# Cross attention's query projection: from float32 products to three passes of rounded halves, with the high weight halves in the buffer of the cached values

### What is the reference?

```python
def cross_attention(h, mem_k, mem_v, w_cq, g_cq, w_co):
    B, L, _ = h.shape
    q = rmsnorm((h @ w_cq).reshape(B, L, X_HEADS, X_HEAD_DIM), g_cq)
    s = jnp.einsum('blhd,bmhd->bhlm', q, mem_k, preferred_element_type=jnp.float32) * X_HEAD_DIM ** -0.5
    p = jax.nn.softmax(s, axis=-1)
    o = jnp.einsum('bhlm,bmhd->blhd', p.astype(mem_v.dtype), mem_v).reshape(B, L, X_WIDTH)
    return o @ w_co

def decoder_stack(x, mem_kv, fox_past, sb_past, pool_prefix, conv_prefix, W):
    for layer in range(DEPTH):
        h = rmsnorm(x, W['norm_mix'][layer])
        ...
        x = x + y
        x = x + cross_attention(rmsnorm(x, W['norm_cross'][layer]), *mem_kv[layer],
                                W['w_cq'][layer], W['g_cq'][layer], W['w_co'][layer])
        h = rmsnorm(x, W['norm_ffn'][layer])
        ...
```

### Which lines change?

The queries are made in three passes. The high weight pieces of `w_cq` go to `big`, columns 4096 to 8191, which is the place of `vC`; the low pieces overwrite the slot. The low tokens of the prompt go to `h`, those of the samples to `PT`. ScalarE makes the two high weight pieces and all high tokens; VectorE makes low weight piece 0 and all low tokens; GpSimd makes low weight piece 1, between the norms of tile 1 and tile 2. SyncE loads the cached values only after the last query tile (`wait_group("z", "cq", l, 2)`), and the output weights before them.

```diff
@@ -340,6 +340,9 @@
 
         wo_hi = [[big_r[:, o_ + q * PIECE:o_ + (q + 1) * PIECE] for q in range(2)] for o_ in (0, 8192)]
         sample_hl = big_r[:, 14336:14336 + KD * 2 * NSAMP].rearrange("p (c h t) -> p c h t", c=KD, h=2)
+        cq_hi = [big_r[:, 4096 + q * PIECE:4096 + (q + 1) * PIECE] for q in range(2)]
+        cross_lo = h_r[:, 0:KD * SEQ].rearrange("p (k t) -> p k t", k=KD)
+        cross_sample_lo = PT_r[:, 0:KD * NSAMP].rearrange("p (k t) -> p k t", k=KD)
         wo_low = [big[:, 15360 + HALF * hf:15360 + HALF * (hf + 1)] for hf in range(2)]
 
         moe_x = [t[:, 0:1024].rearrange("p (k c) -> p k c", k=KD) for t in (hT_r, rounded("kM"))]
@@ -901,12 +904,30 @@
 
             def cross_attention(l):
                 stage = 2 * l + 1
-                w = slot(("cq", l)).rearrange("p (k n) -> p k n", k=KD)
-                wait_hT(3 * l + 1, range(2))
+                w = [[p_.rearrange("p (k n) -> p k n", k=KD // 2) for p_ in (cq_hi[q], lo_piece(("cq", l), q))]
+                     for q in range(2)]
+
+                def query_tile(t):
+                    cols = slice(t * P, t * P + ROWS[t])
+                    tokens_lo = cross_lo[:, :, cols] if t < 2 else cross_sample_lo
+                    b = open_bank("z", "cq", l, t)
+                    for xa, wa in ((0, 0), (1, 0), (0, 1)):
+                        for q in range(2):
+                            if xa == 1:
+                                pe.wait_ge(*taken("tc", 3 * l + 1, t, q))
+                            elif wa == 1:
+                                pe.wait_ge(*lo_ready(("cq", l), q))
+                            else:
+                                pe.wait_ge(*at("w_hi", "cq", l, q))
+                                pe.wait_ge(*at("x_hi", "cq", l, t, q))
+                            for k in range(4 * q, 4 * q + 4):
+                                ins = mm(bank[b][0:ROWS[t], :], tokens_lo[:, k, :] if xa else xs_hi[:, k, cols],
+                                         w[q][wa][:, k - 4 * q, :], start=(xa, wa, k) == (0, 0, 0),
+                                         stop=(wa, k) == (1, KD - 1))
+                    ins.then_inc(full[b], 1)
+
                 for t in range(TILES):
-                    if t == 2:
-                        wait_hT(3 * l + 1, (2,))
-                    token_product(("z", "cq", l, t), hT, w, KD, t)
+                    query_tile(t)
                     if t == 0:
                         tokens_to_channels(3 * l + 1, 2)
                     if t:
@@ -1514,9 +1535,9 @@
                 value_loads(st, 1)
                 for j in range(4):
                     key_load(st + 1, 0, j)
-                wait_group("os", l, 3)
+                stream_load(first + (4 if l == 0 else 3))
+                wait_group("z", "cq", l, 2)
                 value_loads(st + 1, 0)
-                stream_load(first + (4 if l == 0 else 3))
                 for j in range(4, 8):
                     key_load(st + 1, 0, j)
                 for j in range(8):
@@ -1659,8 +1680,8 @@
                 pool.wait_ge(*at("new_keys" if UNITS[u][0:2] == ("k", 1) else "unit", u))
                 pool.dma_start(dst, unit_rows(u)).then_inc(*sets(f"u_out{u % 2}", u, by=16))
 
-            def norm_power(j):
-                for t in range(TILES):
+            def norm_power(j, tiles=range(TILES)):
+                for t in tiles:
                     r = ROWS[t]
                     pool.wait_ge(*at("n_ss", j, t))
                     ts(n_ms[0:r, t:t + 1], n_ss[0:r, t:t + 1], 1.0 / D, EPS, ALU.mult, ALU.add) \
@@ -1752,7 +1773,11 @@
             for l in range(2):
                 after_group("ss", l, 3)
                 gain_load(3 * l + 1)
-                norm_power(3 * l + 1)
+                norm_power(3 * l + 1, range(2))
+                pool.wait_ge(*at("w_hi", "cq", l, 1))
+                tt(lo_piece(("cq", l), 1), raw_piece(("cq", l), 1), cq_hi[1].bitcast(F32), ALU.subtract) \
+                    .then_inc(*sets("w_lo_pool", "cq", l, 1))
+                norm_power(3 * l + 1, (2,))
                 nc.gpsimd.memset(qbd[:, 0:2048], 0.0).then_inc(*sets("qbd0", 2 * l + 1))
                 for t in range(TILES):
                     unit_power(UNIT["cq", l, t])
@@ -1866,6 +1891,20 @@
                     b = take("tc", j, t, 0)
                     copy(hT[:, 0:4, t * P:t * P + ROWS[t]],
                          bank[b][:, :].rearrange("p (k c) -> p k c", k=4)[:, :, 0:ROWS[t]]).then_inc(free[b], 1)
+
+            def cross_tokens_hi(l, t):
+
+                for q in range(2):
+                    b = take("tc", 3 * l + 1, t, q)
+                    copy(xs_hi[:, 4 * q:4 * q + 4, t * P:t * P + ROWS[t]],
+                         bank[b][:, :].rearrange("p (k c) -> p k c", k=4)[:, :, 0:ROWS[t]]).then_inc(*sets("x_hi", "cq", l, t, q))
+
+            def cross_weight_hi(l):
+
+                s, n = slot_of(("cq", l))
+                act.wait_ge(slot_full[s], 16 * n)
+                for q in range(2):
+                    copy(cq_hi[q], raw_piece(("cq", l), q)).then_inc(*sets("w_hi", "cq", l, q))
 
             def unit_squares(u):
                 kind, l, t = UNITS[u]
@@ -2029,6 +2068,7 @@
                 ahead(2 * l, hf, 2)
                 if hf:
                     norm_squares(3 * l + 1, (0,))
+                    cross_weight_hi(l)
                 for g in gs:
                     b = take("ost", l, g)
                     for z in range(2):
@@ -2271,10 +2311,12 @@
             sample_high(0, 1)
             norm_squares(1, (1,))
             for hf in range(2):
-                to_hT(1, (hf,))
+                if hf == 0:
+                    act.wait_ge(*at("n_ss", 1, 1))
+                cross_tokens_hi(0, hf)
                 wo_low_out(0, hf)
             norm_squares(1, (2,))
-            to_hT(1, (2,))
+            cross_tokens_hi(0, 2)
             cross_attention(0)
             def ffn_tokens_hi(t):
                 for kh in range(2):
...
@@ -2505,6 +2549,19 @@
                                   bank[b][:, :].rearrange("p (k c) -> p k c", k=4)[:, :, 0:ROWS[t]]) \
                         .then_inc(free[b], 1)
 
+            def cross_tokens_lo(l, t):
+
+                for q in range(2):
+                    if t == 0:
+                        dve.wait_ge(*at("w_lo", "wo_tokens", l, q))
+                    b, _use = banks.of("tc", 3 * l + 1, t, q)
+                    dve.wait_ge(*at("x_hi", "cq", l, t, q))
+                    cols = slice(t * P, t * P + ROWS[t])
+                    ks = slice(4 * q, 4 * q + 4)
+                    V.tensor_tensor(cross_lo[:, ks, cols] if t < 2 else cross_sample_lo[:, ks, :],
+                                    bank[b][:, :].rearrange("p (k c) -> p k c", k=4)[:, :, 0:ROWS[t]],
+                                    xs_hi[:, ks, cols].bitcast(F32), ALU.subtract).then_inc(free[b], 1)
+
             def unit_reduce(u):
 
                 kind, l, t = UNITS[u]
@@ -2656,6 +2713,9 @@
                     wo_lo(l, 0, 0)
                     wo_lo(l, 0, 1)
                     norm(3 * l + 1, (0,))
+                    dve.wait_ge(*at("w_hi", "cq", l, 0))
+                    V.tensor_tensor(lo_piece(("cq", l), 0), raw_piece(("cq", l), 0), cq_hi[0].bitcast(F32), ALU.subtract) \
+                        .then_inc(*sets("w_lo", "cq", l, 0))
                     residual("wo", l, 3 * l + 1, 1, 1)
                     sample_lo(l, 1)
                     wo_lo(l, 1, 0)
@@ -2950,10 +3010,10 @@
             dve.wait_ge(*taken("Fq"))
             forget_attention()
             for hf in range(2):
-                to_hT(1, (hf,))
+                cross_tokens_lo(0, hf)
                 residual_sample(0, hf)
             norm(1, (2,))
-            to_hT(1, (2,))
+            cross_tokens_lo(0, 2)
             cross_attention(0)
             def ffn_tokens_lo(t):
                 for kh in range(2):
...
```

More of the change, by code:

```diff
@@ L2397, in _ @@
             for hf in range(2):
-                to_hT(4, (hf,))
+                if hf == 0:
+                    act.wait_ge(*at("n_ss", 4, 1))
+                cross_tokens_hi(1, hf)
                 wo_low_out(1, hf)
             norm_squares(4, (2,))
-            to_hT(4, (2,))
+            cross_tokens_hi(1, 2)
             cross_attention(1)
@@ L3110, in _ @@
             for hf in range(2):
-                to_hT(4, (hf,))
+                cross_tokens_lo(1, hf)
                 residual_sample(1, hf)
             norm(4, (2,))
-            to_hT(4, (2,))
+            cross_tokens_lo(1, 2)
             cross_attention(1)
```

### What did one profiled run look like?

The page is one execution under the profiler, slowest core; times in us unless marked ns, Lnnn a source line. Parts: engine busy times, 40 slices in busy tenths (PEclk is TensorE's granted clock), DMA queues, the critical chain, the costliest instruction groups (busy, mean ns, idle before and its releaser), DMA issues.

```text
span 1872.5 us, 23799 instructions
## 1 busy us (share of the span) xinstructions
PE 1785.2 (95%) x8733; PEld 1417.3 (76%) x8733; DVE 1294.9 (69%) x1242; ACT 1073.8 (57%) x1062; POOL 175.8 (9%) x160
## 2 busy tenths in 40 slices
PE   7988998999998997999899999999999999999997
PEld 6776454899997974455688888888888888888886
DVE  5544253534437984343789888898888988889797
ACT  5433333323225465432677877777787777777674
POOL 4220010000004840010100000000000000000010
PEclk9989999899999998999899999999999999999999
DMA  9552326544436543326699999999999999999995
GB/s 305 176 155 69 124 79 225 181 156 134 138 109 213 199 162 96 124 98 227 237 385 366 387 386 367 395 367 386 387 364 396 373 380 390 364 395 376 375 384 204
DMA packets 237005, 497.87 MB, mean 266 GB/s; under 512 B 14928, under 2 KB 46816, under 8 KB 236922
## 3 DMA queue, kind: packets, MB, share of 16 engines
q1 hardware_dynamic: 224218, 479.66, 71.2%
q0 software_dynamic: 4224, 13.01, 1.9%
q10 hardware_dynamic: 8496, 4.33, 0.8%
HBM read 480.46 MB, written 17.35 MB: 266 GB/s over the span
## 4 chain that ended last, share of the span: by engine, by line
PE 87%; DVE 6%; DMA 2%; ACT 2%; issue 1%; POOL 1%; SPq 0%; ACTq 0%; DVEq 0%; POOLq 0%
PE bank L1260 46%; PE bank L1085 8%; PE bank L585 7%; PE bank L619 5%; PE bank L1105 3%; PE bank L618 2%; PE bank L1338 1%; DMA big<-in_we_down 1%; PE bank L1141 1%; PE bank L680 1%; PE bank L826 1%; PE bank L575 1%; PE bank L770 1%; DVE small_ring_r L2555 1%; DMA small_ring<-in_we_down 1%
## 5 line engine op out<-in xcount | busy, mean ns | idle before, releaser
L1860 ACT ACTIVATE big_r<-small_ring 128x2048 fp32r<-128x2048 f32 x248 | 470.6, 1915 | 120.4 <-DMA small_ring<-in_we_up 46.4
L3231 DVE TENSOR_TENSOR small_ring_r<-small_ring,big_r 128x2048 fp32r<-128x2048 f32 x192 | 436.6, 2288 | 36.8 <-ACT big_r L1860 36.0
L1260 PE MATMUL bank<-big_r,hT_r 128*128 128x512 f32 x1024 | 384.7, 393 | 1.6 <-DVE kM_r L3237 1.6
L1260 PE MATMUL bank<-small_ring_r,hT_r 128*128 128x512 f32 x768 | 301.4, 392 | 0.0
L1260 PE MATMUL bank<-big_r,kM_r 128*128 128x512 f32 x704 | 274.6, 390 | 0.0
L3231 DVE TENSOR_TENSOR big_r<-big,small_ring_r 128x2048 fp32r<-128x2048 f32 x96 | 219.3, 2290 | 41.0 <-ACT small_ring_r L1860 40.9
L1260 PEld LDWEIGHTS bank<-big_r,hT_r 128*128 128x128 f32 x1024 | 192.7, 188 | 41.2 <-issue 1.8
L1860 ACT ACTIVATE small_ring_r<-big 128x2048 fp32r<-128x2048 f32 x96 | 183.3, 1915 | 51.4 <-DMA big<-in_we_up 28.8
L1260 PEld LDWEIGHTS bank<-small_ring_r,hT_r 128*128 128x128 f32 x768 | 144.5, 188 | 30.2
L1260 PEld LDWEIGHTS bank<-big_r,kM_r 128*128 128x128 f32 x704 | 132.6, 188 | 26.7
L1860 ACT ACTIVATE big_r<-big 128x2048 fp32r<-128x2048 f32 x59 | 113.2, 1919 | 42.4 <-DMA big<-in_we_up 13.0
(11 more groups left out here) (433 smaller groups left out, 3033.9 us busy)
## 6 DMA issues: line engine op xcount, KB each, us to landing
small_ring<-in_we_gate SPq DMA_DIRECT2D x80, 1024.0 KB, 6.1
small_ring<-in_we_up SPq DMA_DIRECT2D x64, 1024.0 KB, 5.7
big<-in_we_down SPq DMA_DIRECT2D x64, 1024.0 KB, 5.7
big<-in_we_up SPq DMA_DIRECT2D x48, 1024.0 KB, 6.7
small_ring<-in_we_down SPq DMA_DIRECT2D x48, 1024.0 KB, 5.8
big<-in_we_gate SPq DMA_DIRECT2D x32, 1024.0 KB, 5.3
small_ring<-in_w_gate SPq DMA_DIRECT2D x11, 1024.0 KB, 5.4
small_ring<-in_w_up SPq DMA_DIRECT2D x11, 1024.0 KB, 7.9
```

Source lines behind the costliest of these rows:

```text
L1260: ins = mm(dst, x_hi_lo[xa][kk], wcols, start=(m < 2 or j == 0) and kk == 0 and (xa, wa) == (0, 0), stop=(m < 2 or j == STAGES - 1) and kk ...
L1860: return A(out, in_, ACT.Copy)
L3231: V.tensor_tensor(low[i % PRING], raw[i % PRING], high[i % PRING].bitcast(F32), ALU.subtract) \
```

### How long did it take before?

| | |
|---|---|
| median of three runs | 1873.32 us |
| the three runs | 1870.76 to 1876.05 us |
| the profiled execution, its own time | 1874.42 us |
| its span, first to last instruction | 1872.5 us |
| mean granted TensorE clock | 0.978 of full speed |
| TensorE busy | 1785.2 us, 95% of the span |
| VectorE busy | 1294.9 us, 69% |
| ScalarE busy | 1073.8 us, 57% |
| GpSimd busy | 175.8 us, 9% |
| the experts of layer 1 | from 905 us to the end |

### Faster or slower?

About level: a run takes 0.25% more time than it did.

The changed kernel takes 1876.56 us in the median of 20 runs (1871.27 to 1881.84), the kernel before, on the same chip, 1871.51 us of 20 (1865.74 to 1879.26). The ratio is 1.0025, with a 95% interval of 1.0014 to 1.0035: 4.7 us slower, 2.6 to 6.6. The kernel is slower, clear of the noise, but by less than the 0.3% that I set as the bound of "no change" (the upper end of the interval lies above it). I had forecast +2.1 us. The likeliest case came and the time, 1875.4, is close, but the trace shows rival 2 and not my forecast.

The account below looks back on a forecast made before the run. TensorE was taken as the bound, carrying 87% of the span's last-ending chain. Per layer -4.54 + 3.87 + 1.71 = +1.04 us, twice +2.1, took 1873.3 to 1875.4 us; range for 8 in 10: 1868 to 1880.

Parts of the forecast that it names:

- no change: Whole time: within about 0.3%, 5.6 us, of the kernel before, from 1867.7 to 1878.9 us; chance 0.72.
- likeliest case: Tile 1: its norm goes first, then GpSimd's subtraction, delaying `wo_lo`; +1.04 us a layer, 1875.4 us; chance 0.57.
- rival 2: Tile 1: GpSimd gets the port first, its norm ends about 243.5; +2.4 us a layer, 1878.2 us; chance 0.18.
- The products: TensorE's queries: 72 rounded matmuls take 16.49 us instead of 21.03, gaining 4.54 us in each layer.
- wrong altogether: Profile after: query tiles of over 5.5 us without a clock change, or a new wait for values or keys behind 272 us.
- ScalarE, VectorE's piece 0, the tokens, SyncE: Added copies, low piece 0, token work and moved loads fit into idle time or existing waits: cost nothing.
- rival 1: GpSimd's subtraction: the port doesn't matter, so it costs nobody anything; gain 8.4 us, 1864.9 us; chance 0.10.
- the paragraph on GpSimd: Around 237.8 us: tile 1's norm first, GpSimd's low piece 1 at about 239.0, then `wo_lo` taking 6.73 us.
- the wait: TensorE in the output projection: stands 3.87 us for `wo_lo` of piece (1, 1), ready at 245.75 instead of 241.30.
- the clock: TensorE behind its new pause: matmuls at half clock add 1.71 us a layer; bounds nothing and 3 us.
- Rival 3: Port near 239 us: VectorE keeps it, TensorE waits 2.9 us for tile 2; 1870.0 to 1873.3 us; chance 0.10.

Follow-up runs that it names:

- run with the copied piece: Changed kernel with low weight piece 1 not computed on GpSimd; ScalarE rounds the raw piece into its place, result wrong: 1862.96 us, 0.9955 of the kernel before.
- run with the extra wait: Changed kernel with GpSimd also waiting for its own reciprocal root of tile 1 before subtracting: 1871.8 us, 1.001 of the kernel before.
- run in two halves: Changed kernel with low weight piece 1 on VectorE in two halves, one between and one behind the sample additions: 1860.06 us, 0.9943 of the kernel before.

### Why was the prediction right in its case and wrong in its step?

**The products** (4.54 us a layer): right, if 0.1 us a tile too high. A tile behind transposes takes 5.6 us and not 5.5, at a granted clock of 1.00. By the letter that is my sign of "wrong altogether"; it was set too close, for it is worth 0.2 us a layer. The run with the copied piece gives back 4.26 of the 4.54.

**ScalarE, VectorE's piece 0, the tokens, SyncE**: right within 0.4 us. In the copied run they show as one wait of 0.40 us for the norm of tile 2, which my sum had at nothing; rival 1's had it at 0.3. TensorE makes up for it in part: it starts the queries of tile 0 0.23 us behind its last product instead of 0.52. The loads cost 0.2 us a layer by their own run.

**The step that failed** is in the paragraph on GpSimd: "So I take it that the norm of tile 1 goes first, unharmed, at 237.82". I took the order from 587 us, where GpSimd's next instruction was recorded 0.08 us behind the end of its root and lost. The trace of before had a nearer case, the root of tile 2 in the very same stretch, which I had not read. Timelines of GpSimd and VectorE in the kernel before:

```profile
247.65 0.54 POOL L1669 TENSOR_TENSOR nst<-nst,consts 64x1 f32<-64x1 f32 x1
248.14 1.79 POOL L1756 MEMSET big<- 128x2048 f32 x1
...
248.22 1.28 DVE L2608 SCALAR_TENSOR_TENSOR h<-x,nst,gain 64x1024 f32<-64x1024 f32 x1 [2.15 <-POOL nst L1669]
```

There a large instruction of GpSimd, with nothing left to wait for, is recorded 0.05 us before its root's record ends and 0.08 us before the norm. The norm lasted 1.28 us beside the memset, which reads no tensor, so nothing was lost. This is the pair of the changed kernel, in which the subtraction (238.76) starts 0.03 us before the end of the root (238.79) and 0.06 before the norm (238.82). The run with the extra wait shows that the order decided: with it turned, the wait and the clock came out within 0.2 us of my terms, and the distance within 0.25. The 0.08 us of 587 has two more cases in the trace of before, both again a root's first step directly behind another root. Timelines of GpSimd and VectorE:

```profile
29.66 2.48 POOL L1669 TENSOR_TENSOR nst<-nst,consts 128x1 f32<-128x1 f32 x1
32.22 0.19 POOL L1666 TENSOR_SCALAR nst<-nst 128x1 f32<-128x1 f32 x1
32.50 1.47 POOL L1669 TENSOR_TENSOR nst<-nst,consts 128x1 f32<-128x1 f32 x1
34.05 1.28 POOL L1666 TENSOR_SCALAR nst<-nst 64x1 f32<-64x1 f32 x1
...
32.27 1.29 DVE L2608 SCALAR_TENSOR_TENSOR h<-x,nst,gain 128x1024 f32<-128x1024 f32 x1 [0.54 <-POOL nst L1669]
```

So my example was of another kind than the case it stood for, and even its kind doesn't always come second: at 32.22 GpSimd is ahead of the norm by 0.05 us. Why a root's step starts later than a large instruction stays open. Its wait was for ScalarE's work, as the subtraction's was, and in all of these cases that work had been done for 0.5 us or more; no run here separates what delayed it.

**The terms**, for layer 0: the wait was forecast at 3.87 us; it is 5.42 in place of the 1.17 us that TensorE stood there before, +4.25. The clock was forecast at 1.71; it is 2.65, of which 2.4 reach the end, as the eight transposes and nine products of the output projection run at 1.2 GHz. -4.54 + 4.25 + 2.4 is +2.1, and the 0.3 us by which the copied run, too, fell short of 4.54 make the +2.39 measured. Rival 2's sum was -4.54 + 4.4 + 2.5 = +2.4 a layer (twice that is 1878.0 to 1878.1 us, where the prediction has 1878.2). I gave it 0.18; the pair at 248 us, had I read it, would have made it likelier than my own case.

**Why the time is nevertheless near.** The price of the error is 1.2 us a layer in the distances, and 2.6 in the whole time, of 1876. The case "no change" held both my forecast and most of rival 2. The rest is luck: the difference of 4.7 us is more than twice the 2.1 that I forecast and at the upper end of my likeliest range (-1.3 to +4.7), and 1875.4 comes within 1.2 us of 1876.56 only because the three runs of before that I added to had a median 1.8 us above that of the twenty.

**Rivals 1 and 3.** Rival 1 is not the case: the piece on GpSimd costs 6.3 to 6.7 us a layer. The gain that it foresaw, 8.4 us, is about what the kernel reaches when the piece lies elsewhere: 8.4 by the copied run's ratio, 8.7 by the distances of the run in two halves. Rival 3's order appears when GpSimd is held until behind `wo_lo`. I had put it at -1.7 a layer, or 0 with a low clock; it gives +0.1 and +1.2, the latter with a clock that cost 2.6.

The Trainium skill, "SBUF — State Buffer", Who interferes with whom, has VectorE and GpSimd contend when VectorE has two inputs in SBUF, the on-chip memory, and GpSimd reads SBUF. The traces agree: beside GpSimd's subtraction the norm, `wo_lo` and the sample addition of two SBUF tensors are held in one run or another, while with GpSimd behind `wo_lo` the two low token pieces, with one input in PSUM, take 1.28 us and the addition from a bank 0.67.

### What carries over to other kernels?

When two engines want the same resource at an event, look for the exact pair in the trace before choosing who is first: in the changed kernel the engine that made the event went on at once, since its next wait was long met, and 0.06 us decided whether TensorE stood for 5.42 us in one place or for 1.17 and 3.71 in two, and how long the clock stayed low. Lay a large GpSimd instruction on SBUF where VectorE has slack and TensorE has long work: the same one cost 6.5 us at one place and 1.3 at another, and VectorE did it in half the time in two pieces laid into its gaps, for nothing. And a pause of TensorE is priced with the clock behind it: here the 4.25 us of added pause took 2.4 more.

### What was not expected of the hardware?

The clock behind equal pauses of 5.42 us cost 2.65 and 2.29 us and, in the repeated run, 1.3 and 2.3: the same kernel, another length at 0.50. My 1.71, taken from one pause, lies inside that spread. Contention holds even the smallest instruction: a step of one column on GpSimd took 0.18 us alone and 1.16 us beside VectorE's subtraction, and in the kernel before the root of tile 1 pays this already, 1.58 us, beside `wo_lo` (1, 0). And engine order at a semaphore can be turned by a wait on one's own result: GpSimd's subtraction then started 0.15 us behind the end of its root's record instead of 0.03 ahead of it, and 0.11 us behind the norm.
